# Opening modulation of a two-layer generator: by feature block and interleaved with the key projection, instead of all ahead of it

### What is the reference?

```python
silu_c, silu_cc = silu(c), silu(c_ctx)                  # (1024,) each
sh1, sc1, ... = split(silu_c @ w_mod[0] + b_mod[0], 6)  # latent tokens
csh1, csc1, ... = split(silu_cc @ w_mod[0] + b_mod[0], 6)   # context tokens
hx = x   * rsqrt(mean(x * x)   + EPS) * (1 + sc1)  + sh1
hc = ctx * rsqrt(mean(ctx * ctx) + EPS) * (1 + csc1) + csh1
p  = concat(hx, hc) @ w_in[0]     # keys and values first, then the other mixers
```

### What was edited?

The scale and shift weights are stored by block of output features: a slot holds, for one block, the columns of scale and of shift for all eight input blocks. The slot of block 0 is loaded first, then x, then the others between and behind the first two slabs. The two modulation vectors stand in columns 0 and 1 of a group of 32, the rest zero; a block's eight products go to four groups of 32 columns of the array, and a matrix that selects and adds the groups turns the result into columns. The products of block k+2 stand ahead of tile k of the first slab. Ten products with no reader stand behind those of block 0. The decay logarithms move behind the norm.

```diff
+START_SLOTS = 6
+CG = 32
...
-    c_cols = new("c_cols", [P, KB, 2])
+    start_slot = [at(f"start_slot{i}", [P, KB, 2 * P], work + 8192 * i) for i in range(START_SLOTS)]
+    start_rows = [at(f"start_rows{i}", [P, 2 * P], work + 49152 + 1024 * i) for i in range(2)]
+    c_cols = at("c_cols", [P, KB, CG], work + 51200)
...
-            for i in range(KB):
-                if i == 7:
-                    sp.wait_ge(start_used, 1)
-                sp.dma_start(start_slot[i % 7][:, :], io["start_mods"][i, :, :]).then_inc(start_loaded[i], 16)
-                if 3 <= i < 7:
-                    j = i - 3
-                    sp.dma_start(x[:, 2 * j:2 * j + 2, :], io["x"][:, 2 * j:2 * j + 2, :]).then_inc(x_loaded[j], 16)
+            load_start(0)
+            for j in range(KB // 2):
+                load_x(j)
             load_slab(0, 0)
+            load_start(1)
+            load_start(2)
             load_slab(1, 1)
+            for b in range(3, KB):
+                load_start(b)
...
                 if s == 2:
-
-                    sp.wait_ge(start_turned, 2)
...
+            def move_start_rows(b):
+
+                act.wait_ge(start_used, b + 1)
+                if b >= 2:
+                    act.wait_ge(start_turned, b - 1)
+                nc.scalar.activation(start_rows[b % 2][:, :], aux(0)[:, 0:2 * P], ACT.Copy).then_inc(start_rows_ready, 1)
...
                 if name == "n1_0":
-                    act.wait_ge(start_used, KB)
-                    nc.scalar.activation(start_rows[:, 0:D], pair[0][0:2, :], ACT.Copy).then_inc(start_rows_ready, 1)
+                    move_start_rows(1)
+                    move_start_rows(2)
                 cols = [(0, 0, T)] + ([(1, T, TC)] if ncol == TC else [])
                 for k in range(KB):
...
                         nc.scalar.activation(h_hi[:, k, a:b], nt[k % 2][:, a:b], ACT.Identity,
                                              bias=mod(l, st, sh, k)).then_inc(s["hi_ready"], 1)
+                    if name == "n1_0" and k + 3 < KB:
+                        move_start_rows(k + 3)
...
                 if l == 0:
+                    move_start_rows(0)
                     norm("n1_0", TC, 0, SH1, lambda k: act.wait_ge(x_loaded[k // 2], 16))
+                    act.wait_ge(ld_ready, 1)
+                    nc.scalar.activation(ldt[:, 0, :], ldt[:, 1, :], ACT.Exp, scale=-1.0).then_inc(ld_ready, 1)
...
                 def scale(k):
-                    if name == "n1_0" and k < 2:
-                        first_mods(k, k, 1 if k == 0 else KB - 1)
+                    if name == "n1_0":
+                        first_mods(k)
...
                 norm(f"n1_{l}", TC, l, SC1, SH1)
+                if l == 0:
+                    log_decays()
...
-            def start_mods(k):
-
-                pe.wait_ge(start_loaded[k], 16)
-                for j in range(4):
-                    ins = nc.tensor.matmul(pair[j // 2][0:2, j % 2 * 512:j % 2 * 512 + 512], c_cols[:, k, :],
-                                           start_slot[k % 7][:, j * 512:j * 512 + 512], start=k == 0, stop=k == KB - 1)
+            def start_mods(b):
+
+                pe.wait_ge(start_loaded[b], 16)
+                if b:
+                    pe.wait_ge(start_rows_ready, b)
+                for k in range(KB):
+                    g = k % 4 * CG
+                    ins = nc.tensor.matmul(aux(0)[g:g + CG, 0:2 * P], c_cols[:, k, :], start_slot[start_place(b)][:, k, :],
+                                           start=k < 4, stop=k >= 4)
                 ins.then_inc(start_used, 1)
...
+            def keep_busy(n):
+
+                for _ in range(n):
+                    nc.tensor.matmul(pair[0][:, 0:2 * P], start_slot[0][:, 0, 0:P], start_slot[0][:, 1, :], start=True,
+                                     stop=True)
+
+            def turn_mods(b):
+
+                pe.wait_ge(start_rows_ready, b + 1)
+                if b:
+                    pe.wait_ge(start_ready, 2 * b)
+                for kind in range(2):
+                    ins = nc.tensor.matmul(aux(1)[:, 4 * b + 2 * kind:4 * b + 2 * kind + 2],
+                                           start_rows[b % 2][:, kind * P:kind * P + P], small[:, 4:6], start=True, stop=True)
+                ins.then_inc(start_turned, 1)
...
                     pe.wait_ge(c_ready, 1)
-                    for k in range(KB):
-                        start_mods(k)
-                        if k == KB - 2:
-                            pe.wait_ge(first_loaded, 16 * 3)
-                            sum_squares("n1_0", TC)
+                    start_mods(0)
+                    keep_busy(10)
+                    sum_squares("n1_0", TC)
+                    start_mods(1)
+                    pe.wait_ge(first_loaded, 16 * 2)
                     spread_roots("n1_0", TC)
-                    turn_mods()
+                    turn_mods(0)
+                    turn_mods(1)
...
-                first_pair(PLAN[l, "kv"], all_k, h_hi, h_lo, both, parts_ready(n1["hi_ready"], n1["h_ready"], 2),
-                           in_turns(KB, 3))
+                kv_rest = (all_k, h_hi, h_lo, both, parts_ready(n1["hi_ready"], n1["h_ready"], 2))
+                if l == 0:
+
+                    for k in range(KB + 3):
+                        if k + 2 < KB:
+                            start_mods(k + 2)
+                        if k == 3:
+                            begin(1, 1, None)
+                        if k >= 3:
+                            tile(1, 1, k - 3, *kv_rest)
+                        if k + 2 < KB:
+                            turn_mods(k + 2)
+                        if k == 0:
+                            begin(0, 0, None)
+                        if k < KB:
+                            tile(0, 0, k, *kv_rest)
+                else:
+                    first_pair(PLAN[l, "kv"], *kv_rest, in_turns(KB, 3))
```

More of the change, by code:

```diff
@@ L37, with start_place @@
 SH1, SC1, G1, SH2, SC2, G2 = range(6)
+START_SLOTS = 6
+CG = 32
+def start_place(b):
+    return b if b < START_SLOTS else b - START_SLOTS + 2
 Y_ORDER = [6, 7, 0, 1, 2, 3, 4, 5]
@@ L162, in build_program @@
     rope_sin = new("rope_sin", [P, T])
-    ident = new("ident", [P, P])
     chan = new("chan", [P, 2 * P])
-    small = new("small", [P, 4])
+    ident_small = new("ident_small", [P, P + 6])
+    ident, small = ident_small[:, 0:P], ident_small[:, P:P + 6]
     eps = new("eps", [P, 1])
@@ L221, in build_program @@
     sq_sum = at("sq_sum", [P, TC], work + 58368)
-    start_slot = [at(f"start_slot{i}", [P, 2 * D], work + (8192 * i if i < 6 else 75776)) for i in range(7)]
-    start_rows = at("start_rows", [2, 2 * D], work + 67584)
+    start_slot = [at(f"start_slot{i}", [P, KB, 2 * P], work + 8192 * i) for i in range(START_SLOTS)]
+    start_rows = [at(f"start_rows{i}", [P, 2 * P], work + 49152 + 1024 * i) for i in range(2)]
+    c_cols = at("c_cols", [P, KB, CG], work + 51200)
     pair = [nc.alloc_psum_tensor(f"pair{i}", [P, 1024], fp32) for i in range(2)]
@@ L310, in load_mods, with load_x, load_start @@
                     sp.dma_start(mod_slot[j % 2][:, :], io["mods"][j, :, :]).then_inc(mod_loaded[j % 2], 16)
-            for i in range(KB):
-                if i == 7:
-                    sp.wait_ge(start_used, 1)
-                sp.dma_start(start_slot[i % 7][:, :], io["start_mods"][i, :, :]).then_inc(start_loaded[i], 16)
-                if 3 <= i < 7:
-                    j = i - 3
-                    sp.dma_start(x[:, 2 * j:2 * j + 2, :], io["x"][:, 2 * j:2 * j + 2, :]).then_inc(x_loaded[j], 16)
+            def load_x(j):
+                sp.dma_start(x[:, 2 * j:2 * j + 2, :], io["x"][:, 2 * j:2 * j + 2, :]).then_inc(x_loaded[j], 16)
+            def load_start(b):
+                if b >= START_SLOTS:
+                    sp.wait_ge(start_used, start_place(b) + 1)
+                sp.dma_start(start_slot[start_place(b)][:, :, :], io["start_mods"][b, :, :, :])\
+                    .then_inc(start_loaded[b], 16)
+            load_start(0)
+            for j in range(KB // 2):
+                load_x(j)
             load_slab(0, 0)
+            load_start(1)
+            load_start(2)
             load_slab(1, 1)
+            for b in range(3, KB):
+                load_start(b)
             tab = io["tables"]
@@ L323, in _ @@
                              (expo[:, :, :].rearrange("p a b -> p (a b)"), tab[:, 2 * T:2 * T + 6 * CH]),
-                             (chan[:, :], tab[:, 1920:2176])):
+                             (chan[:, :], tab[:, 1792:2048])):
                 sp.dma_start(dst, src).then_inc(consts_loaded, 16)
@@ L411, in _ @@
             act.dma_start(c_cols[:, :, :], io["c_cols"]).then_inc(c_cols_loaded, 16)
-            for dst, src in ((vecs[:, :], io["vecs"]), (ident[:, :], tab[:, 1792:1920]), (small[:, :], tab[:, 2176:2180])):
+            for dst, src in ((vecs[:, :], io["vecs"]), (ident_small[:, :], tab[:, 2048:2048 + P + 6])):
                 act.dma_start(dst, src).then_inc(first_loaded, 16)
```

(56 more changed lines are left out.)

### What did one profiled run look like?

How to read it: one execution, slowest core, us unless ns; L and a number is a source line. 1 busy time by engine, 2 the same in 40 slices (tenths; PEclk the granted TensorE clock), 3 DMA queues, 4 the chain that set the end, 5 groups by cost and what they waited for, 6 DMA issues and landing times.

```text
span 1668.1 us, 24031 instructions
## 1 busy us (share of the span) xinstructions
PE 1600.2 (96%) x8780; PEld 1328.9 (80%) x8780; DVE 905.4 (54%) x1310; ACT 326.7 (20%) x489; POOL 893.1 (54%) x846
## 2 busy tenths in 40 slices
PE   8999899989899999999999998998999999999997
PEld 2778788878788888888888887877877788888886
DVE  2697544376778865784277626635543542242343
ACT  2512111231321200221022214121231320120221
POOL 1156333385355465554455442554466677777774
PEclk9999999999899999999999998999999999999999
DMA  8245111243143343332334222331223232323322
GB/s 347 91 162 170 45 41 50 73 152 106 60 141 109 119 158 101 126 126 76 99 117 131 82 76 70 107 92 61 64 76 101 76 99 90 101 97 105 101 88 101
DMA packets 49644, 174.52 MB, mean 105 GB/s; under 512 B 6449, under 2 KB 6833, under 8 KB 48561
## 3 DMA queue, kind: packets, MB, share of 16 engines
q1 hardware_dynamic: 45504, 167.79, 30.1%
q10 hardware_dynamic: 4080, 5.94, 1.3%
HBM read 167.41 MB, written 2.10 MB: 102 GB/s over the span
## 4 chain that ended last, share of the span: by engine, by line
PE 72%; DVE 17%; issue 5%; ACT 2%; POOL 1%; DMA 1%; DVEq 1%; ACTq 1%; SPq 0%; POOLq 0%
PE pair L1020 63%; DVE aux L631 3%; DVE tg L962 2%; PE pair L1073 2%; DVE tv L962 2%; DVE h_lo L736 1%; DVE nt L720 1%; DVE hid_lo L990 1%; PE aux L1232 1%; DVE tv L987 1%; POOL w_lo L401 1%; ACT hid_hi L609 1%; PE aux L1202 1%; PE aux L1290 1%; ACT tv L601 1%
## 5 line engine op out<-in xcount | busy, mean ns | idle before, releaser
L399 POOL TENSOR_SCALAR w_hi<-raw 128x512 fp32r<-128x512 f32 (+1 forms) x420 | 298.7, 711 | 719.0 <-PE pair L1020 628.9
L401 POOL TENSOR_TENSOR w_lo<-raw,w_hi 128x512 fp32r<-128x512 f32 (+1 forms) x420 | 596.0, 1419 | 35.1
L1020 PE MATMUL pair<-h_hi,w_hi 128*128 128x512 f32 x1888 | 572.3, 361 | 11.6 <-POOL w_lo L401 7.2
L1020 PE MATMUL pair<-h_lo,w_hi 128*128 128x512 f32 x1888 | 567.0, 358 | 11.1 <-DVE h_lo L736 9.3
L1020 PE MATMUL pair<-h_hi,w_lo 128*128 128x512 f32 x1888 | 563.0, 356 | 0.0
L1020 PEld LDWEIGHTS pair<-h_lo,w_hi 128*128 128x128 f32 x1888 | 310.4, 190 | 73.2 <-DVE h_lo L736 18.4
L1020 PEld LDWEIGHTS pair<-h_hi,w_hi 128*128 128x128 f32 x1888 | 311.7, 191 | 69.1 <-issue 12.0
L1020 PEld LDWEIGHTS pair<-h_hi,w_lo 128*128 128x128 f32 x1888 | 311.0, 190 | 51.7
L631 DVE CUSTOM_DVE_ANT_0 aux<-mod_slot,c_b 128x1024 f32<-128x1024 f32 x160 | 227.3, 1420 | 7.1 <-DMA mod_slot<-in_mods 4.0
L926 DVE SCALAR_TENSOR_TENSOR x<-pair,modv,x 128x256 f32 (+3 forms) x96 | 60.6, 659 | 217.5 <-PE pair L1020 217.4
L1020 PE MATMUL pair<-hid_hi,w_hi 128*128 128x512 f32 (+1 forms) x528 | 161.2, 360 | 5.0 <-ACT hid_hi L609 5.0
(11 more groups left out here) (136 smaller groups left out, 1006.0 us busy)
## 6 DMA issues: line engine op xcount, KB each, us to landing
raw<-in_slabs SPq DMA_DIRECT2D x210, 512.0 KB, 3.4
mod_slot<-in_mods SPq DMA_DIRECT2D x80, 512.0 KB, 3.5
start_slot<-in_start_mods SPq DMA_DIRECT2D x8, 1024.0 KB, 13.5
x<-in_x SPq DMA_DIRECT2D x4, 768.0 KB, 18.1
rot<-kT ACTq DMA_DIRECT2D x32, 64.0 KB, 2.1
rot<-Y ACTq DMA_DIRECT2D x32, 64.0 KB, 2.2
out<-fin SPq DMA_DIRECT2D x8, 256.0 KB, 2.1
c_b<-in_c SPq DMA_DIRECT2D x1, 512.0 KB, 4.0
```

Of the source, the lines that this page charges most:

```text
L399: nc.gpsimd.tensor_scalar(w_hi[p][:, a:b], raw[p][:, a:b], 1.0, 1.0, ALU.mult, ALU.mult).then_inc(split, 1)
L401: nc.gpsimd.tensor_tensor(w_lo[p][:, a:b], raw[p][:, a:b], w_hi[p][:, a:b].bitcast(fp32), ALU.subtract).then_inc(split, 1)
L1020: ins = nc.tensor.matmul(out[:, a:b], wt, xt[:, a:b], start=first and k == 0, stop=last and k == 2)
```

### How long did it take before?

| | |
|---|---|
| time, median of three runs | 1658.15 us |
| profiled execution's own time | 1669.98 us |
| its span | 1668.1 us |
| TensorE busy (matmul) | 1600.2 us, 96% |
| VectorE busy | 905.4 us, 54% |
| GpSimd busy | 893.1 us, 54% |
| ScalarE busy | 326.7 us, 20% |
| chain that ended last: TensorE, VectorE | 72%, 17% |
| slots of start_mods | 8 of 1024 KB |
| parts of x | 4 of 768 KB |

### What happened to the run time?

New time over old: 0.9954, so close to no change.

The kernel with the change takes 1654.7 us (median of eight runs, 1650.95 to 1660.36). The kernel before, run beside it, takes 1662.58 us (eight runs, 1657.6 to 1666.35). The ratio is 0.9954 with a 95% interval of 0.9938 to 0.9971: the change makes the kernel faster by about 7.6 us (4.8 to 10.3).

What follows compares the result with a forecast made beforehand. TensorE was taken to bound the kernel, busy 96%. A first tile some 19 us earlier, less 8 to 13 us for rounds and about 2 for low clock, was taken as 12 us gained: 1646 us, range 1640 to 1654.

Steps and rivals of the forecast that it cites:

- the path: Ahead of the first tile: the transfer, then a serial chain; x behind one slot is in at about 14 us.
- A count that was wrong by two: Modulation products: 0.42 us per 512-column product, so about 1.7 us for a block of eight at 256, one after another.
- A round: Block products, ScalarE's copy, h_hi, h_lo and the last third of the tile: 3.5 to 4.4 us, where before VectorE allowed 2.2.
- The first tile: Start of the key projection: about 29 us instead of 48.58, some 19 us earlier.
- the low clock: During the interleaved rounds, TensorE's low clock gives back about 2 us.
- A sum that does not come out: End of the first two slabs: at 58 to 66 us, 7 to 15 us earlier, taken as 12.
- What the rounds give back: Between the first tiles, six rounds with block products give back 8 to 13 us of the earlier start.
- Everything behind it shifts along: Behind the first two slabs, the rest of the kernel should move by the same gain, taken as 12 us.
- The rival: Interleaved stretch at half clock, rounds about 7.5 us, pair's end near 88, kernel 1673 us; slower by over 0.5%: chance 0.05.

### Why was the prediction wrong?

The forecast was 1646 us, 12 us faster than before, with a range of 1640 to 1654. Measured were 1654.7 us and a ratio of 0.9954 (0.9938 to 0.9971), about 7.6 us faster. The direction was right; the gain was put too high, and the cause was named wrongly. About half of the 8.7 us between 1646 and 1654.7 is the starting point: the forecast was counted from 1658.15 us, and the kernel before took 1662.58 us beside the change.

**The cause.** The step that failed first is the path: the prediction said that the transfer sets the opening, since x stands behind seven of eight weight slots, and that bringing x forward is what gains. The runs showed otherwise. What bounded the opening was TensorE's own time for the modulation products, and the main cause of the gain is that the change puts the eight products of a block into four groups of 32 columns, which run largely at the same time. With the groups undone and all the rest of the change kept, a block takes 3.64 us in place of 1.07 us at full clock, the first two slabs end at 85.04 us in place of 66.42 us, and the kernel is 0.6% slower than the one before (ratio 1.0064, 1.004 to 1.0089), not faster. With x brought forward in the old kernel and its products left as they were, the kernel became slower too (ratio 1.005, 1.0031 to 1.0069), and the two slabs ended at 80.41 us against 72.81 us before.

**Why the trace misled.** The last squares of the kernel before wait for a DMA, and the DMA share is 1.01 from 11.29 to 32.30 us; both are true, and neither makes the transfer the bound. TensorE was busy for all 21.01 us of that window, without a gap, and 36 us passed from its first product to its last. The test that was left out is to lay the two side by side: 1 MB arrives in 2.5 us, and its products take 3.5 us at full clock. Still, the two limits lay close together. In the kernel before, the last addition of the squares ended at 30.92 us and TensorE turned to their sums at 32.84 us:

```profile
29.96 0.96 DVE L685 TENSOR_TENSOR sq_sum<-sq_sum,sq 128x768 f32<-128x768 f32 x1 [2.35 <-ACT sq L452]
...
32.84 1.50 PE L1099 MATMUL aux<-ones,sq_sum 128*128 128x1 f32 x12
```

With shorter products and x left behind the slots, x would have been the next limit; by these two numbers, as an estimate, the sums could start some 2 us sooner and no more. The groups without the early x were not run, so it is shown that the gain needs the groups, and not how much the early x adds to them.

**A count that was wrong by two.** The prediction took 0.42 us for a product of 512 columns and so 1.7 us for a block if its products run one after another. The 0.42 us are one of two passes that the trace shows for each of these products: before, 64 instructions stand for 32 products. One after another a block takes 3.64 us. A round, from one block's products to the next block's, was put at 3.5 to 4.4 us. That it came out there at full clock (3.91 us) is luck of two errors: the serial price was halved, and the overlap by 3.4 was left open as "less if the four column groups overlap".

**The first tile.** It was forecast for about 29 us and came at 34.01 us. The sums began at 19.95 us as forecast (19.5), but then TensorE ran at a granted clock of 0.51 from 19.95 to 30.00: the sums took 5.2 us where they took 3.2 us before, a block 1.93 us where it later took 1.07 us, the spreading of the roots 2.93 us where it took 1.6 us. Together these are 4.2 of the 5 us. The prediction gave the low clock about 2 us, all of it in the rounds, and nothing ahead of the first tile.

**A sum that does not come out.** From a first tile 19 us earlier the prediction took 8 to 13 us for the rounds and about 2 us for the clock. That leaves 4 to 9 us at the end of the first two slabs. It wrote 7 to 15 us and took 12, so the forecast gain does not follow from its own terms.

**What the rounds give back.** From the first tile to the end of the first two slabs it took 32.4 us against 24.2 us before, so 8.2 us were given back where the terms for rounds and clock said 10 to 15. With the filler (the ten products with no reader ahead of the sums) left out, that stretch ran at the full level and took 28.9 us, so there 4.7 us were given back; the stretch before held 7.11 us at a granted clock of 0.52. That something is given back was right; the term for the rounds was too large, and that for the clock (3.5 us between the executions with and without filler) too small. The measured 6.4 us at the end of the two slabs lies inside the 4 to 9 us by luck, as a first tile 5 us late and rounds that cost less nearly cancel. The giving back is not a loss in sum: with all blocks ahead of the first tile that stretch takes 22.9 us, but the first tile comes 12.6 us later and the two slabs end 3.0 us later than with the change, while the kernel's ratio is 0.9956 (0.9937 to 0.9974), the same within what can be measured.

**Everything behind it shifts along.** Set beside the kernels' times this looks right: with the change the first two slabs end 6.4 us earlier and the kernel is 7.6 us faster; with x alone brought forward 7.6 us later and about 8.3 us slower; with the column groups undone 12.2 us later and about 10.6 us slower. Inside the traces the shift does not stay the same. The first key slab of the second layer starts to be copied out at 1029.6 us before and at 1017.3 us with the change, 12.3 us earlier, and the span is 15.4 us shorter; with the groups undone, 12.2 us late has become 1.5 us late at that place (1031.1 us). The profiled execution of before took 7.4 us more than its median, so part of this can belong to that execution; how much stays open. Shifts of 4 us do not show in the kernel's time: two variants of the change, one without filler and one with h_hi made ahead of the copy of the rows, whose first two slabs end at 62.4 and 62.3 us in the trace, have ratios of 0.9965 (0.9948 to 0.9983) and 0.9934 (0.9911 to 0.9956), and single runs of the first lie 15 us apart.

**The rival.** The half clock through the whole interleaved stretch, with 1673 us, did not come: the first three rounds took 4.86, 5.66 and 4.72 us, the next two 3.9 us each, at full clock. That the filler ahead of the sums gains anything was not shown: with none of it the ratio is 0.9965 (0.9948 to 0.9983), with 18 products in place of ten 0.993 (0.9905 to 0.9955), and the clock was at 0.51 behind the sums' start in the profile with 18 as well.

### What carries over to other kernels?

Before a stretch is called bound by its transfer, lay the consumer's time for one piece (here 3.5 us) beside the time in which a piece arrives (2.5 us). An engine that is busy without a gap over the whole stretch is the first suspect, even where another engine is seen waiting for a DMA. Here the modulation's products had 32 stationary columns of 128, of which two carry values; spreading them over four column groups, added up in the small products that turn the rows into columns anyway, took a block from 3.64 to 1.07 us, and the early loads alone gained nothing. Count instructions against the source before a duration of the trace is taken for one call. And add a forecast's terms up once more before its last line is written.

### What did the runs show of the hardware?

Sixteen passes of 128x256 in float32 took 3.64 us with one column group and 1.07 us with four, at full clock: a factor of 3.4. The Trainium skill, TensorEngine Tiling (Array Packing), Key Properties, says that different tiles can load weights and multiply in parallel, and its Theoretical Speedup gives up to four times for a small dimension of at most 32; the traces agree, with 3.4 times.

VectorE slowed while GpSimd was splitting weights. Seven small steps of the decay logarithms took 1.67 us in the kernel before, while GpSimd had nothing to do; behind the norm, with the change, they took 4.29 us, with GpSimd's splits running beside them from 63.06 us on. The timeline with the change:

```profile
62.88 0.21 DVE L686 TENSOR_TENSOR ldt<-ldt 128x48 f32<-128x48 f32 x1
63.12 0.59 DVE L687 TENSOR_SCALAR ldt<-ldt 128x48 f32<-128x48 f32 x1
63.75 4.29 DVE L689 SCALAR_TENSOR_TENSOR ldt<-ldt 128x48 f32<-128x48 f32 x7
...
71.71 1.23 DVE L657 CUSTOM_DVE_ANT_0 aux<-mod_slot,c_b 128x1024 f32<-128x1024 f32 x1
```

The later modulation of VectorE (L657) thus begins 5.3 us behind the end of the first two slabs (71.71 - 66.42), where it was 4.1 us before (76.89 - 72.81). The Trainium skill, SBUF — State Buffer, section "SBUF: two separate sides", says that VectorE and GpSimd exclude each other on a shared pair of ports for a whole instruction, where VectorE's operation runs in a 2-port mode or has two inputs in SBUF, the latter only against a GpSimd operation that reads SBUF, as the splits do. The step that grew from 0.24 to 0.61 us on average has two such inputs, which agrees. The step ahead of it (L687) has one, and grew too, from 0.19 to 0.59 us, ending at 63.71 us just behind a GpSimd operation that ran from 63.06 to 63.68 us; whether it ran in a 2-port mode isn't shown.

The clock row of a profile can read 1.00 while TensorE runs at the half level: without the filler a block took 1.93 us at a row of 1.00, just as it did at 0.50 with it. What an idle stretch does to the clock was not settled here.
